# A decoder layer with stick-breaking and latent attention: buffers shared between stages, weights loaded earlier, group ends spaced out, and one turn in four split by ScalarE

**Trace summary.** The page is one execution under the profiler, slowest core; times in us unless marked ns, Lnnn a source line. Parts: engine busy times, 40 slices in busy tenths (PEclk is TensorE's granted clock), DMA queues, the critical chain, the costliest instruction groups (busy, mean ns, idle before and its releaser), DMA issues. The chain is left out here.

```text
span 2163.4 us, 32782 instructions
## 1 busy us (share of the span) xinstructions
PE 1924.4 (89%) x9697; PEld 1571.3 (73%) x9697; DVE 1239.1 (57%) x1862; ACT 953.3 (44%) x1894; POOL 1011.9 (47%) x1035
## 2 busy tenths in 40 slices
PE   6389999997999997598989889499999999985998
PEld 1258888886999996377777777278787887874886
DVE  1731111114555555598989888378787888872111
ACT  1521111114333333377767667367676775762000
POOL 0400000000333333199889889567777776781122
PEclk9689999998999998699999999789899998997999
DMA  8326563445455554732517150453342534105664
GB/s 293 106 78 185 155 180 107 136 151 186 163 195 185 187 179 136 180 72 62 142 36 180 32 125 0 110 115 79 78 107 51 117 78 86 52 20 194 194 183 147
DMA packets 225371, 273.69 MB, mean 127 GB/s; under 512 B 13776, under 2 KB 161520, under 8 KB 219616
## 3 DMA queue, kind: packets, MB, share of 16 engines
q1 hardware_dynamic: 219936, 259.76, 42.4%
q10 hardware_dynamic: 5312, 12.58, 1.8%
HBM read 159.06 MB, written 109.05 MB: 124 GB/s over the span
## 5 line engine op out<-in xcount | busy, mean ns | idle before, releaser
L1944 POOL TENSOR_TENSOR mla_wl<-mla_w,mla_wh 128x512 fp32r<-128x512 f32 (+1 forms) x320 | 374.6, 1184 | 158.5 <-ACT mla_wh L1980 150.6
L1465 POOL TENSOR_TENSOR sb_wl<-sb_wf,sb_wh 128x512 fp32r<-128x512 f32 (+2 forms) x240 | 285.5, 1190 | 19.2
L1563 DVE TENSOR_TENSOR_SCAN sb_w<-sb_kp,sb_w,sb_beside 128x512 f32<-128x512 f32 x192 | 245.4, 1278 | 36.9 <-ACT sb_kp L1486 20.6
L1979 ACT ACTIVATE mla_w<-mla_zt 128x512 f32<-128x512 f32 (+1 forms) x320 | 170.6, 533 | 126.8 <-PE mla_zt L2133 62.9
L568 PE MATMUL pt_po<-h_hi,pt_wh 128*128 128x512 f32 x512 | 200.3, 391 | 9.4 <-DVE pt_wl L499 9.4
L569 PE MATMUL pt_po<-h_lo,pt_wh 128*128 128x512 f32 x512 | 199.9, 390 | 0.0
L570 PE MATMUL pt_po<-h_hi,pt_wl 128*128 128x512 f32 x512 | 199.9, 390 | 0.0
L2021 DVE TENSOR_REDUCE mla_nmx<-mla_zn 128x1 f32<-128x512 f32 (+2 forms) x320 | 191.8, 601 | 11.2 <-PE mla_zn L2100 7.3
L1486 ACT ACTIVATE sb_kp<-sb_z 128x512 f32<-128x512 f32 (+3 forms) x320 | 168.4, 530 | 33.7 <-PE sb_z L1646 16.1
L1643 PE MATMUL sb_z<-sb_kk,sb_qh 128*128 128x512 f32 (+3 forms) x320 | 132.8, 415 | 54.8 <-ACT sb_kp L1486 30.3
L1463 POOL CAST sb_wh<-sb_wf 128x512 fp32r<-128x512 f32 (+2 forms) x240 | 142.1, 592 | 72.3 <-ACT sb_wf L1497 61.8
(11 more groups left out here) (229 smaller groups left out, 4384.5 us busy)
## 6 DMA issues: line engine op xcount, KB each, us to landing
mod_wada<-in_w_ada SPq DMA_DIRECT2D x6, 2048.0 KB, 8.4
qk_mla<-tk_th SPq DMA_DIRECT2D x64, 192.0 KB, 2.1
qk_mla<-tk_tl SPq DMA_DIRECT2D x64, 192.0 KB, 2.3
mod_x<-in_x ACTq DMA_DIRECT2D x16, 512.0 KB, 4.2
pt_w<-in_w_feat SPq DMA_DIRECT2D x16, 512.0 KB, 6.0
hT<-h_hi SPq DMA_DIRECT2D x16, 512.0 KB, 3.6
hT<-h_lo SPq DMA_DIRECT2D x16, 512.0 KB, 5.2
qk_sb<-pt_oh SPq DMA_DIRECT2D x32, 256.0 KB, 2.5
```

The costliest lines, as they stand in the source:

```text
L1465: nc.gpsimd.tensor_tensor(wl[i][:, lo:GW], wf[i][:, lo:GW], wh[i][:, lo:GW].bitcast(F32), ALU.subtract).then_inc(s_plo, 1)
L1563: nc.vector.tensor_tensor_scan(kept, keeps, beside[:, 0:b - a], 1.0 if u["n"] == 0 else w[u["g"]][:, u["r"], b:b + 1], ALU.mult, ALU.bypas ...
L1944: nc.gpsimd.tensor_tensor(wl[i][:, cols], w[i][:, cols], wh[i][:, cols].bitcast(F32), ALU.subtract).then_inc(s_lo, 1)
L1979: nc.scalar.activation(w[i][:, cols], zt[x % 2][:, cols], ACT.Exp).then_inc(s_w, 1)
```

**Timings so far.**

| what | value |
| --- | --- |
| median of three runs | 2162.2 us (2160.57 to 2168.74) |
| the profiled execution: its own time, its span | 2165.11 us, 2163.4 us |
| busy share of the span: PE, DVE, ACT, POOL | 89%, 57%, 44%, 47% |
| granted TensorE clock, mean | 0.933 of full speed |
| `attend_sb`: first load issued, first and last matmul | 872.2, 888.8, 1382.3 us |
| `attend_sb`'s last 42 us, 1345 to 1387: busy PE, POOL | 25.8, 35.2 us |
| `attend_mla`: first load issued, its constants ready on ScalarE, VectorE's four zero rows written, first matmul | 1391.1, 1393.7, 1397.7, 1400.5 us |
| `output`: first load issued, first matmul, end of the first 128 tokens' matmuls | 1958.0, 1966.5, 1987.2 us |

**Task.**

```python
def _stick_breaking_attention(q, k, v):
    # A[t,s] = beta[t,s] * prod_{s<j<t} (1 - beta[t,j]), s < t
    ...
    z = jnp.einsum('bhqd,bhkd->bhqk', qi, k) * inv_sqrt_d
    log_keep = jnp.where(strict, jax.nn.log_sigmoid(-z), 0.0)
    after = lax.cumsum(log_keep, axis=3, reverse=True) - log_keep
    w = jnp.where(strict, jnp.exp(jax.nn.log_sigmoid(z) + after), 0.0)
    return jnp.einsum('bhqk,bhkd->bhqd', w, v)
...
o_sb = o_sb * jax.nn.silu(g_sb)
o_mla = _causal_softmax_attention(q, k, v_mla) * jax.nn.silu(g_mla)
return x + gate * (jnp.concatenate([o_sb, o_mla], axis=-1) @ w_out)
```

**Patch.** The stick-breaking and the latent stage now share their key, query and value buffers, which are allocated outside both. `attend_sb` starts with the operands of its first group: its first unit waits for the keys and the last 512 queries only, the latter issued from ScalarE's queue. In its last head pair it loads the first `qh`, `kh`, `ql` and `v` of the latent stage, whose start then loads `kl` alone. The output weights are loaded in the last head pair of the latent stage, into buffers that exist beside it. The steps that end a group stand some turns later in each engine's order. In the turns with x % 4 == 1, ScalarE writes both the rounded `wh` and the whole `wf`, and GpSimd only subtracts.

```diff
+    def rounded(self, x):
+        return x % self.RING in (0, 2)
...
-def attend_sb(nc, t, qk, vS, gates, mix):
+def attend_sb(nc, t, qk, vS, gates, mix, shared, qkM, vM):
...
+        buf = {"kk": shared.kh, "qh": shared.qh, "ql": shared.ql}
+        v = shared.v
...
-            for hp in range(2):
-                load_qk(0, hp)
+            late = slice((GROUPS - 1) * GW, S)
+            for at in range(2):
+                sp.dma_start(buf["kk"][0][at * HD:(at + 1) * HD, :].bitcast(F32), qk[at, H * HD:H * HD + HD, :]
+                             ).then_inc(s_first, 16)
+            for dst, l in (("qh", 0), ("ql", 1)):
+                for at in range(2):
+                    sp.dma_start(buf[dst][0][at * HD:(at + 1) * HD, 0:late.start].bitcast(F32), qk[l, 0:HD, 0:late.start]
+                                 ).then_inc(s_qk[0], 16)
...
             load_v(0, 0)
+            load_qk(0, 1)
...
+                else:
+                    for dst, which, l, sem in ((shared.qh, 0, 0, shared.s_qkh), (shared.kh, 1, 0, shared.s_qkh),
+                                               (shared.ql, 0, 1, shared.s_qkl)):
+                        sp.dma_start(dst[0][0:QK, :].rearrange("p (n c) -> p n c", n=NB).bitcast(F32),
+                                     qkM[which, l, :, :, 0:P].rearrange("n p c -> p n c")).then_inc(sem, 16)
...
+                else:
+                    sp.dma_start(v[0][:].bitcast(F32), vM[:, :, 0:P].rearrange("n p c -> p n c")).then_inc(shared.s_v, 16)
...
-                nc.gpsimd.tensor_copy(wh[i][:, lo:GW], wf[i][:, lo:GW]).then_inc(s_phi, 1)
-                pool.wait_ge(s_phi, pooled)
+                if plan.rounded(x):
+                    nc.gpsimd.tensor_copy(wh[i][:, lo:GW], wf[i][:, lo:GW]).then_inc(s_phi, 1)
+                    pool.wait_ge(s_phi, it * plan.rounded_to(T - 1) + plan.rounded_to(x))
...
+            for dst, l in (("qh", 0), ("ql", 1)):
+                for at in range(2):
+                    act.dma_start(buf[dst][0][at * HD:(at + 1) * HD, late].bitcast(F32), qk[l, 0:HD, late]
+                                  ).then_inc(s_first, 16)
...
+                    if not plan.rounded(x):
+                        reached(act, s_pv, k + 1 - RING)
+                        nc.scalar.activation(wh[x % RING][:, lo:GW], pt[x % PTS][:, lo:GW], ACT.Copy, bias=-1.0)
...
-                for body, after in ((half_sum, AFTER), (high, AFTER + 1)):
+                for body, after in ((half_sum, AFTER), (high, AFTER + 3)):
...
-                for body, after in ((finish, AFTER), (low, AFTER + 2)):
+                for body, after in ((finish, AFTER), (low, AFTER + 4)):
...
+                if n == 0 and isinstance(it, int):
+                    pe.wait_ge(s_first, 96)
...
-                  gate=LAG, quotient=LAG + 2, mh=LAG + 2, ml=LAG + 3)
+                  gate=LAG, quotient=LAG + 3, mh=LAG + 5, ml=LAG + 6)
...
-            load_qk(0, 0)
-            load_v(0, 0)
+            sp.dma_start(kl[0][0:QK, :].rearrange("p (n c) -> p n c", n=NB).bitcast(F32),
+                         qkS[1, 1, :, :, 0:P].rearrange("n p c -> p n c")).then_inc(s_qkl[0], 16)
...
+                if last:
+                    for k in range(KD):
+                        sp.dma_start(wout.w[k][:], t["w_out"][0, k * P:(k + 1) * P, :]).then_inc(wout.s_w, 16)
...
-            for k in range(KD):
-                sp.dma_start(w[k][:], t["w_out"][0, k * P:(k + 1) * P, :]).then_inc(s_w[k], 16)
-                if k in (1, 3):
-                    load(k // 2, k // 2)
+            for b in range(2):
+                load(b, b)
...
+            act.wait_ge(wout.s_w, 16 * KD)
             for k in range(KD):
-                act.wait_ge(s_w[k], 16)
```

More of the change, by code:

```diff
@@ L47 @@
 Tables = namedtuple('Tables', 'cc ss')
+Shared = namedtuple('Shared', 'kh qh ql v s_qkh s_qkl s_v')
+OutWeights = namedtuple('OutWeights', 'w s_w')
 class Stage:
@@ L1286, in pooled_to, with rounded_to @@
         return x + 1 - (x + 1) // self.RING
+    def rounded(self, x):
+        return x % self.RING in (0, 2)
+    def rounded_to(self, x):
+        return sum(self.rounded(y) for y in range(x + 1))
     def others_to(self, x):
@@ L1321, in attend_sb @@
         maskr = m.sb("maskr", [P, P], F32R)
-        buf = {x: [m.sb(f"{x}{i}", [P, S], F32R) for i in range(2)] for x in ("kk", "qh", "ql")}
-        v = [m.sb(f"v{i}", [P, NB, P], F32R) for i in range(2)]
+        buf = {"kk": shared.kh, "qh": shared.qh, "ql": shared.ql}
+        v = shared.v
         w = [m.sb(f"w{g}", [P, QG, (g + 1) * GW]) for g in range(GROUPS)]
@@ L1343, in attend_sb @@
         s_qk = [m.sem(f"qk{i}") for i in range(2)]
+        s_first = m.sem("first")
         s_v = [m.sem(f"v{i}") for i in range(2)]
@@ L1405, in store @@
                                  src[g % 2][:].bitcast(F32)).then_inc(s_st[g % 2], 16)
-            for hp in range(2):
-                load_qk(0, hp)
+            late = slice((GROUPS - 1) * GW, S)
[6 more added lines that the diff above has]
+                                 ).then_inc(s_qk[0], 16)
+            sp.sem_inc(s_qk[0], 32)
             load_v(0, 0)
+            load_qk(0, 1)
             def body(it, start, last):
@@ L1419, in body @@
                 load_v(it, 1)
+                sp.wait_ge(s_z, it * U + U // 2)
+                sp.sem_inc(s_step, 1)
                 if not last:
-                    sp.wait_ge(s_z, it * U + U // 2)
-                    sp.sem_inc(s_step, 1)
                     load_qk(it + 1, 0)
-                    sp.wait_ge(s_pv, it * T + T // 2)
-                    sp.sem_inc(s_step, 1)
+                else:
[3 more added lines that the diff above has]
+                                     qkM[which, l, :, :, 0:P].rearrange("n p c -> p n c")).then_inc(sem, 16)
+                sp.wait_ge(s_pv, it * T + T // 2)
+                sp.sem_inc(s_step, 1)
+                if not last:
                     load_v(it + 1, 0)
+                else:
+                    sp.dma_start(v[0][:].bitcast(F32), vM[:, :, 0:P].rearrange("n p c -> p n c")).then_inc(shared.s_v, 16)
                 for g in (3, 2):
@@ L1541, in _ @@
             slot(PAIRS, plan.rest)
-            for x in range(AFTER + 2):
+            for x in range(AFTER + 5):
                 group_ends(PAIRS, x)
@@ L1634, in unit @@
                 hp, i = u["head"], u["g"] * QG + u["r"]
-                if n in (0, U // 2):
+                if n == 0 and isinstance(it, int):
+                    pe.wait_ge(s_first, 96)
+                elif n in (0, plan.groups[0]["units"] if isinstance(it, int) else 0, U // 2):
                     pe.wait_ge(s_qk[hp], it * 96 + 96)
@@ L1753, in at, with attend_mla @@
         return found
-def attend_mla(nc, t, qkS, vS, gates, mix):
+def attend_mla(nc, t, qkS, vS, gates, mix, shared, wout):
     plan = Turns()
@@ L1771, in attend_mla @@
     delays = dict(nm=-AHEAD, pm=2 - AHEAD, row=2 - AHEAD, sum=LAG, inv=LAG, spread=LAG + 1, half=LAG, sums=LAG + 1, add=LAG,
-                  gate=LAG, quotient=LAG + 2, mh=LAG + 2, ml=LAG + 3)
-    TAIL = LAG + 3
+                  gate=LAG, quotient=LAG + 3, mh=LAG + 5, ml=LAG + 6)
+    TAIL = LAG + 6
     with ExitStack() as ctx:
@@ L1783, in attend_mla @@
         maskr = [m.sb(f"maskr{i}", [P, P], F32R) for i in range(2)]
-        kh, kl, qh, ql = ([m.sb(f"{x}{i}", [P, S], F32R) for i in range(2)] for x in ("kh", "kl", "qh", "ql"))
-        v = [m.sb(f"v{i}", [P, NB, P], F32R) for i in range(2)]
+        kh, qh, ql, v = shared.kh, shared.qh, shared.ql, shared.v
+        kl = [m.sb(f"kl{i}", [P, S], F32R) for i in range(2)]
         w = [m.sb(f"w{i}", [P, GW]) for i in range(RING)]
@@ L1807, in attend_mla @@
         s_rows = m.sem("rows")
-        s_qkh = [m.sem(f"qkh{i}") for i in range(2)]
-        s_qkl = [m.sem(f"qkl{i}") for i in range(2)]
-        s_v = [m.sem(f"v{i}") for i in range(2)]
+        s_qkh = [shared.s_qkh, m.sem("qkh1")]
+        s_qkl = [shared.s_qkl, m.sem("qkl1")]
+        s_v = [shared.s_v, m.sem("v1")]
         s_gate = m.sem("gate")
@@ L2169, in _, with output @@
             run(pe, dict(piece=piece, pm=to_row, turn=scores, product=product, spread=spread, sum=over_keys))
-def output(nc, t, keep, mix_sb, mix_mla, out):
+def output(nc, t, keep, mix_sb, mix_mla, out, wout):
     with ExitStack() as ctx:
@@ L2177, in output @@
         s_step = m.sem("step")
-        w = [m.sb(f"w{i}", [P, D]) for i in range(KD)]
+        w = wout.w
         wh = m.sb("wh", [P, KD, D], F32R)
@@ L2185, in output @@
         po = [m.ps(f"po{i}", [P, D]) for i in range(2)]
-        s_w = [m.sem(f"w{i}") for i in range(KD)]
         s_wh = m.sem("wh")
@@ L2319, in build @@
         early.close()
[L2320 to L2323, removed]
+        sems = [nc.alloc_semaphore(x) for x in ("first_qkh", "first_qkl", "first_v", "w_out")]
+        with ExitStack() as both:
+            shared = Shared(*([both.enter_context(nc.sbuf_tensor(f"{x}{i}", [P, S], F32R)) for i in range(2)]
```

(9 more changed lines are left out.)

**Predicted.** The prediction saw load waits at three stage starts and stalls between engines, with no engine full inside the stick-breaking stage. Its terms, 21 + 10 + 3 + 5 = 39 us, gave about 2123 us, range 2102 to 2144 us.

**After the run.** Change in run time: -2.4%.

The changed kernel takes 2111.1 us (median of four runs, 2108.0 to 2114.3) where the kernel before takes 2161.4 us in the runs beside it: 50.3 us less, a ratio of 0.9763 with a 95% interval of 0.9731 to 0.9795. The profiled execution took 2108.0 us, its span is 2106.3 us.

The account below looks back on a forecast made before the run.

Parts of the forecast that it names:

- The latent group ends: Latent stage: of 25.9 us of ScalarE stalls at group ends, TensorE was credited with getting 5 us back.
- The doubled ScalarE turns: Stick-breaking stage: 47 us off GpSimd, some 45 us onto ScalarE; worth 3 us in the drain, little elsewhere.
- The way to a slower time that the forecast named: Stick-breaking stage: 80 doubled turns each delay an awaited sigmoid 0.59 us, 47 us in all, near 2188 us; slower: 0.03.
- The stick-breaking group ends: Stick-breaking stage: moving the gated-sum step back two turns removes most sigmoid and group-end stalls, credited 10 us.
- The three stage starts: Shorter load waits at the starts: stick-breaking 6 us, latent about 3.5 us, output 12 us; about 21 us together.

**Why the prediction was right in its direction and range, and wrong in two of its terms.**

The main cause of the outcome is that the steps which end a group of the latent stage stand later in each engine's order. With only these put back the changed kernel took 2143.4 us in place of 2111.1; with only these moved, the kernel before took 2132.8 us in place of 2161.9. That is 29 to 32 of the 50 us. Three steps were moved together (the quotient, the high part and the low part), and no run tells how much each of them gives.

Forecast were 2123 us, 39 us less, within 2102 to 2144; measured were 2111.1 us, 50.3 us less. Point by point:

- **The latent group ends were put at 5 us: wrong, by a factor of six.** The forecast saw ScalarE stand 25.9 us at the sixteen group ends and asked only how much of that TensorE waits for. Even that was put too low: TensorE's idle time in the stage fell by 9.4 us with the whole change, by 10.8 with the group ends alone moved, and rose by 14.8 when they alone were put back. The larger part, which the step left out, is the clock. After the pauses at a group end TensorE's granted clock fell to its lower level, 1.2 GHz, for some microseconds (a 512-column matmul took 0.63 us in place of 0.39), and the same matmuls kept it busy 521.0 us before and 493.9 us after: 27.1 us less. With the group ends alone put back the busy time was 512.6 us, 18.8 us more than with the whole change; with them alone moved it was 493.9 us. So the slower matmuls cost between 1.3 and 2.9 times the idle time, depending on the pair compared. The Trainium skill, "TensorE: Matmul & The Clock Gate", Part 1, says that the clock is set by how busy the engine has recently been; the trace agrees at the group end shown, with a stretch at 0.50 after 2.56 us of work in 5 us. The trace of the kernel before had a mean clock of 0.92 in this stage, which was there to be asked about.
- **The doubled ScalarE turns (one in four, in which ScalarE writes both copies and GpSimd only subtracts) were called worth 3 us in the drain "and little elsewhere": wrong.** The drain did give 3.9 us. But among the units ScalarE also makes the sigmoids for which TensorE waits, and with the cast back on GpSimd in those turns the units took 443.0 us in place of 459.9, and the kernel 2100.4 us in place of 2111.1. So this part of the change costs 10.7 us. The forecast took ScalarE's busy time, 272 of 385 us, for room, and expected 45 us more work on it; its busy time rose by 29.2 us (953.3 to 982.5 us in the whole execution). Less work than expected did the harm, because the engine works in order, and the second copy stands in front of sigmoids that TensorE awaits. TensorE's wait for the sigmoid was 34.1 us with the doubled turns and 12.9 us without. The way to a slower time that the forecast named had this mechanism and priced it at 47 us, too much; its price is 16.9 us among the units.
- **The stick-breaking group ends were put at 10 us: right.** With them alone put back the changed kernel took 2122.6 us, 11.5 us more. Between the profiles before and after nothing of it is to be seen, since the doubled turns took more.
- **The three stage starts were put at 21 us (6, 3.5 and 12); the profiles give about 15.** The latent stage saved 3.5 us as forecast: its first matmul came 6.8 us earlier behind its first load, and then waited 3.4 us for the maximum that stood behind VectorE's four zero rows. The output stage saved 9.2 us in place of 12: the forecast let the first tokens' load and the splitting of the weights set the pace, but from its first matmul on TensorE was busy 13.97 of the 14.0 us to the end of that block, the first 6 us of them at a granted clock of 0.50 to 0.61. The stick-breaking stage saved 2.6 us in place of 6: the forecast halved the data that must land, but the loads that are not needed yet were issued beside the needed ones. From the rates in the trace about 2.9 MB had moved when the first matmul began (4 us at 169, 8 at 225 and 2 at 220 GB/s), though it needs 1.5 MB, and the last pieces of the queries, 128 KB each, landed a median 10.9 us after issue. The stretches from the last matmul of a stage to the first load of the next grew by 2.4 us around the latent stage. No run tried the loads by themselves; with only the latent group ends put back the change still saved 18.5 us, in which the two stick-breaking terms about cancel, and that fits these 15 us.

Two errors of opposite sign, some 25 us too little for the latent group ends and some 14 us too much for the doubled turns (3 us gained forecast, 10.7 us lost measured), partly cancelled; the range held because of that as much as because of the sum.

**What to carry to other kernels.**

A wait on an in-order engine can cost more than the time that TensorE stands idle for it, as it did here: look at the granted clock of the slices behind each pause, and count the slower matmuls too. Steps that end a group and depend on a chain over several engines belong a few turns later, where their input is long there. And before work is moved from a busy engine to one with a lower busy share, look at whom the second engine keeps waiting: here GpSimd, busy 84% of the units before the change, held up TensorE by 3.9 us, and ScalarE, at 70%, by 30.3 us.

**What was not expected of the hardware.**

After a pause of 1.42 us, and still within a second one of 1.09 us, TensorE's clock fell (the slice of 1 us from 1649 us has 0.65), and then stood at 0.50 for a whole slice of 5 us; the two pauses lie within 4 us. In the latent stage of the kernel before, 23 of 104 slices of 5 us had a lowered clock though TensorE was busy 95% of the stage. Nor did the clock rise soon where the stage begins: from 1400 to 1420 us TensorE was busy 3.70, 4.00, 4.59 and 5.00 of each 5 us and the clock stayed at 0.50, and the changed kernel shows the same from 1390 to 1410 us. No run here looked into that.

VectorE's operations at a group end took longer than the same shape elsewhere: the quotient and the low part took 1.76 us each in the stretch shown, while the last ones of the stage, with GpSimd idle, took 0.69 us. The Trainium skill, "GPSIMD Engine Reference", section "1. Specifications", says that GpSimd shares its SBUF interfaces with VectorE and contends with instructions of two SBUF inputs, which these have. The trace agrees: the 168 additions of the same shape into `mla_pa`, which have one input in PSUM, took 0.68 to 0.70 us throughout, beside GpSimd's work as well. But no run here took GpSimd's work away to show it.
